# Heads' stream of the first block: from one pair at a time to turns of two pairs

### What is the reference?

```python
def hybrid_layer(x, ...):
    h = rms_norm(x, attn_pre_gain)
    u = h @ w_in
    (qa, ka, va, qb, kcb, vcb, ksb, vsb, kwb, vwb, g_nsa, g_a, g_b) = jnp.split(u, offsets, axis=-1)
    ...
    o_a = swa_sink_attention(qa, ka, va, attn_sinks)
    ...
    gates = jax.nn.sigmoid(g_nsa).reshape(b, s, B_KV_HEADS, rb, 3)
    o_b = nsa_attention(qb_raw, qb_rot, kc, vc, ks, vs, kw, vw, gates)
    mixed = jax.nn.sigmoid(g_a) * (o_a @ w_branch_a) + jax.nn.sigmoid(g_b) * (o_b @ w_branch_b)
    x = x + rms_norm(mixed @ w_out, attn_post_gain)
    ...
```

### Which lines change?

Pairs go in turns of two. TensorE issues the scores of p+2 and p+3, then a gate step, the transposes of p, two gate steps, the transposes of p+1, a gate step, and the value sums of p and of p+1. ScalarE goes: eviction of p, exponentials of p+2, eviction of p+1, exponentials of p+3; every second turn then evicts a gate tile, evicts the sums of four pairs (heads_out, which stood one pair later before) and casts the next weights. VectorE goes: maxima of p+2, normalising of p+1, maxima of p+3, normalising of p+2. The banks, buffers and the instructions themselves stay.

```diff
--- before.py
+++ after.py
@@ -917,15 +917,18 @@
 
                 pe.wait_ge(act_done, seq.at("n1.col"))
                 token_major("tm", both, TM_COLS, banks=(4, 5, 6, 7), between=cmp_out)
-                for p in range(NP):
+                for p in range(0, NP, 2):
                     if p + 2 < NP:
                         scores(p + 2)
+                        scores(p + 3)
                     gate_step(2 * p)
                     turn(p)
                     gate_step(2 * p + 1)
-                    if p:
-                        weigh(p - 1)
-                weigh(NP - 1)
+                    gate_step(2 * p + 2)
+                    turn(p + 1)
+                    gate_step(2 * p + 3)
+                    weigh(p)
+                    weigh(p + 1)
                 for r in range(8):
                     a, b = 2 * (r % 2), 2 * (r % 2) + 1
                     if r >= 2:
@@ -1555,19 +1558,22 @@
                                    scale=token_rs[:, t:t + 1]).then_inc(act_done, seq.step())
                     act.activation(gate[:, t, :], psum[:, 4 + t, GATE_C:TM_COLS], ACT.Exp, scale=minus_token_rs[:, t:t + 1]) \
                         .then_inc(act_done, seq.step(f"tm.e{t}"))
-                for p in range(NP):
-                    if 1 < p + 1 < NP:
-                        exps(p + 1)
+                for p in range(0, NP, 2):
                     evict(p)
-                    if p == 1:
+                    if p + 2 < NP:
+                        exps(p + 2)
+                    evict(p + 1)
+                    if p + 2 < NP:
+                        exps(p + 3)
+                    if p == 0:
                         cast_weights()
-                    if p and p % 4 == 0:
-                        heads_out(p // 4 - 1)
-                    if p % 4 == 3:
+                    if p % 4 == 2:
                         n = p // 4
                         act.wait_ge(slot_used, seq.at(f"gates.t{n}"))
                         act.activation(big[:, n * T:(n + 1) * T], psum[:, 7, :], ACT.Copy) \
                             .then_inc(act_done, seq.step(f"gates.d{n}"))
+                        if n < NP // 4 - 1:
+                            heads_out(n)
                         cast_weights()
                 for k in LAST_PAIR_LAST:
                     if k == 0:
@@ -2235,18 +2241,21 @@
                 maxima(0)
                 maxima(1)
                 split_weights(1)
-                for p in range(NP):
-                    if 1 < p + 1 < NP:
-                        maxima(p + 1)
-                    normalise(p)
-                    if p == 0:
-                        dve.wait_ge(act_done, seq.at("tm.e2"))
-                        flat_gate = gate.rearrange("p t c -> p (t c)")
-                        dve.tensor_scalar(flat_gate, flat_gate, 1.0, None, ALU.add).then_inc(dve_done, seq.step())
-                        dve.wait_ge(dve_done, seq.so_far())
-                        dve.reciprocal(flat_gate, flat_gate).then_inc(dve_done, seq.step())
-                        dve.wait_ge(dve_done, seq.so_far())
-                    if p % 4 == 1:
+                normalise(0)
+                dve.wait_ge(act_done, seq.at("tm.e2"))
+                flat_gate = gate.rearrange("p t c -> p (t c)")
+                dve.tensor_scalar(flat_gate, flat_gate, 1.0, None, ALU.add).then_inc(dve_done, seq.step())
+                dve.wait_ge(dve_done, seq.so_far())
+                dve.reciprocal(flat_gate, flat_gate).then_inc(dve_done, seq.step())
+                dve.wait_ge(dve_done, seq.so_far())
+                for p in range(0, NP, 2):
+                    if p + 2 < NP:
+                        maxima(p + 2)
+                    normalise(p + 1)
+                    if p + 2 < NP:
+                        maxima(p + 3)
+                        normalise(p + 2)
+                    if p % 4 == 0:
                         split_weights(1)
                 split_weights(1)
                 for k in LAST_PAIR_LAST:
```

### Where does the old version spend its time?

How to read it: one execution, slowest core, us unless ns; L and a number is a source line. 1 busy time by engine, 2 the same in 40 slices (tenths; PEclk the granted TensorE clock), 3 DMA queues, 4 the chain that set the end, 5 groups by cost and what they waited for, 6 DMA issues and landing times.

```text
span 3550.9 us, 50016 instructions
## 1 busy us (share of the span) xinstructions
PE 3408.3 (96%) x16710; PEld 2674.1 (75%) x16710; DVE 2485.3 (70%) x3707; ACT 1888.2 (53%) x2964; POOL 379.1 (11%) x371
## 2 busy tenths in 40 slices
PE   8999999999999999999989998999999999999997
PEld 6766788787766788787778876888888676778885
DVE  6676577727677577726656547999999556579996
ACT  5666422325566422324542335888888446268885
POOL 0010100001010100001034201111111000011110
PEclk9999999999999999999999998999999999899999
DMA  4211232232211222222200007999999321189995
GB/s 163 78 43 51 75 101 95 89 100 77 78 43 54 77 95 95 92 97 86 83 30 1 7 18 260 358 364 368 358 372 386 122 72 35 42 296 371 388 382 199
DMA packets 161082, 541.88 MB, mean 153 GB/s; under 512 B 28192, under 2 KB 28192, under 8 KB 160800
## 3 DMA queue, kind: packets, MB, share of 16 engines
q1 hardware_dynamic: 141408, 510.37, 40.0%
q0 software_dynamic: 16256, 16.84, 1.4%
q10 hardware_dynamic: 3264, 12.58, 0.9%
HBM read 547.02 MB, written 34.60 MB: 164 GB/s over the span
## 4 chain that ended last, share of the span: by engine, by line
PE 87%; DVE 6%; ACT 3%; issue 2%; DMA 1%; POOL 0%; ACTq 0%; SPq 0%; POOLq 0%; DVEq 0%
PE psum L731 24%; PE psum L733 23%; PE psum L732 23%; PE psum L1031 4%; PE psum L881 2%; PE psum L913 2%; PE psum L895 1%; PE psum L1222 1%; DVE arena L2063 1%; PE psum L805 1%; PE psum L1228 1%; DMA arena<-rows_out_m 1%; PE psum L1171 1%; DVE arena L2391 1%; ACT highs L1420 1%
## 5 line engine op out<-in xcount | busy, mean ns | idle before, releaser
L2742 DVE TENSOR_TENSOR ew_r<-arena,ehigh_r 128x1024 fp32r<-128x1024 f32 x648 | 750.5, 1219 | 25.6 <-ACT ehigh_r L1887 25.2
L1420 ACT ACTIVATE highs<-ring 128x1024 fp32r<-128x1024 f32 x292 | 308.4, 1057 | 683.7 <-PE psum L733 677.9
L1887 ACT ACTIVATE ehigh_r<-arena 128x1024 fp32r<-128x1024 f32 x648 | 632.3, 1053 | 37.1 <-DVE arena L2733 24.0
L2035 DVE TENSOR_TENSOR ring_rounded<-ring,highs 128x1024 fp32r<-128x1024 f32 x292 | 358.4, 1228 | 417.6 <-ACT highs L1420 417.5
L733 PE MATMUL psum<-oab_r,ring_rounded 128*128 128x512 f32 x1424 | 563.8, 396 | 0.0
L731 PE MATMUL psum<-oab_r,highs 128*128 128x512 f32 x1360 | 558.6, 411 | 5.1 <-DVE fm_r L2255 4.3
L732 PE MATMUL psum<-h_r,highs 128*128 128x512 f32 x1232 | 484.3, 393 | 0.0
L731 PE MATMUL psum<-ehigh_r,xT_high_r 128*128 128x512 f32 x864 | 352.9, 408 | 12.9 <-issue 6.6
L733 PE MATMUL psum<-ehigh_r,xT_low_r 128*128 128x512 f32 x864 | 341.2, 395 | 0.0
L732 PE MATMUL psum<-ew_r,xT_high_r 128*128 128x512 f32 x864 | 339.6, 393 | 0.0
L731 PEld LDWEIGHTS psum<-oab_r,highs 128*128 128x128 f32 x1360 | 256.2, 188 | 92.1 <-issue 33.4
(11 more groups left out here) (383 smaller groups left out, 6249.4 us busy)
## 6 DMA issues: line engine op xcount, KB each, us to landing
arena<-in_moe_w SPq DMA_DIRECT2D x648, 512.0 KB, 5.9
ring<-in_wstream SPq DMA_DIRECT2D x312, 512.0 KB, 3.4
arena<-rows_out_m ACTq DMA_DIRECT2D x8, 1024.0 KB, 8.1
rows_in_m<-arena ACTq DMA_DIRECT2D x4, 1024.0 KB, 4.0
x<-in_xT SPq DMA_DIRECT2D x8, 256.0 KB, 7.2
result<-x SPq DMA_DIRECT2D x8, 256.0 KB, 2.1
const<-in_const SPq DMA_DIRECT2D x1, 1112.5 KB, 9.6
arena<-rows_in_m,arena POOLq DMA_INDIRECT x58, 6.4
```

Source lines behind the costliest of these rows:

```text
L1420: act.activation(highs[:, r % HIGHS, :], ring[:, r, :], ACT.Copy) \
L1887: act.activation(ehigh_r[p], ew[:, p, :], ACT.Copy).then_inc(expert_cast[mi], 1)
L2035: dve.tensor_tensor(ring_r[:, c % R, :], ring[:, c % R, :], high.bitcast(F32), ALU.subtract).then_inc(weights_split, seq.step(ch="split"))
L2742: TT(ew_r[p], ew[:, p, :], ehigh_r[p].bitcast(F32), ALU.subtract).then_inc(expert_split[mi], 1)
```

### How fast was the old version?

| | |
|---|---|
| time, median of 3 | 3549.63 us (3541.72 to 3550.85) |
| span of the profiled execution | 3550.9 us |
| granted clock, mean | 0.982 |
| TensorE busy | 3408.3 us (96%) |
| VectorE busy | 2485.3 us (70%) |
| ScalarE busy | 1888.2 us (53%) |
| GpSimd busy | 379.1 us (11%) |
| chain that ended last | TensorE 87%, VectorE 6%, ScalarE 3%, issue 2%, DMA 1% |

### Did it help?

Change in run time: -0.61%.

| | before | after |
|---|---|---|
| time, median of 4 runs each | 3546.95 us (3541.72 to 3550.85) | 3525.43 us (3523.18 to 3525.85) |
| ratio | | 0.9939, 95% interval 0.9927 to 0.9952 |
| span of the profiled execution | 3550.9 us | 3521.4 us |
| stream of pairs, first layer | 207.96 us | 197.77 us |
| stream of pairs, second layer | 210.86 us | 197.73 us |

A forecast was written before the change was run, and what follows sets the result against it. The prediction took TensorE to bound the reordered stretch. From 3549.6 us it took off 13.4 for gate-product switches and 3 for value sums to scores, and added 4 for waits: 3537 us, range 3522 to 3556.

The forecast's parts named there:

- the prediction's sum: For the whole kernel: 3549.6 - 13.4 - 3 + 4 = 3537 us.
- TensorE bounds the stream: In the reordered stretch TensorE sets the time, busy 30.00 of 30.00 us, against VectorE 23.16 and ScalarE 19.70.
- A turn saves one change into and one change out of gate products: On TensorE between gate products and small matmuls: 0.11 + 0.10 = 0.21 us a turn, 64 turns, both layers 13.4 us.
- The change from value sums to scores is halved: On TensorE, half the switches from value sums to scores go, saving an estimated 3 us.
- New waits: Scores of p+3 go out early, but their maxima queue on VectorE behind other work; put at 4 us lost.
- a loop in which the scores of p+5 need the exponentials of p+3: Through maxima, normalising and exponentials: estimated 5 to 6 us against a turn of some 6, exceeding it for the widest pairs.
- The rival: The loop ends last in most turns: 0.45 us waiting in each of 64, 29 us, so 3565 us; slower given 0.13.

### Why the gain came, and why it was larger than the prediction's sum

The kernel became 21.5 us faster (3546.95 to 3525.43 us) because TensorE, which was the limit in the stream of head pairs, changes less often between kinds of matmul, and because blocks of the same kind share one start (the part of a block's time that does not grow with its size). The two streams of pairs shortened by 10.2 us each at an equal clock, 20.4 us of the 21.5; no matmul was removed. With only the scores of two pairs put together the streams lost 11.8 us, with only the value sums put together 5.0 us, and with only the orders of ScalarE and VectorE changed the kernel took as long as before (ratio 0.9999).

The prices, from the spacing of starts on TensorE:

| | single | shared | per turn | both layers |
|---|---|---|---|---|
| start of a block of scores | 2 x 0.63 us (256 columns) | 1.06 us | 0.20 us | 12.8 us |
| start of value sums (selected with windowed) | 2 x 0.59 us (8 instructions each) | 1.03 us | 0.15 us in every second turn | 4.8 us |
| gate product to value sums | 0.32 us | 0.23 us once | 0.09 us | 5.8 us |
| first gate matmul behind scores or value sums | 0.34 us | 0.23 us once | 0.11 us | 7.0 us |
| sum before waits | | | | 30.4 us |

The waits that the new order brings take about 10 us of it: in a layer, 2.7 us ahead of transposes, 1.5 us at three blocks of scores and 0.7 us within transposes that start late. In the first layer scores fell by 4.9 us: 30 shared starts are 6.0, scores of one pair now stand ahead of the stream (0.4), and 1.5 went to the three waits.

The prediction went in these steps.

- TensorE bounds the stream, and other engines do not. Right. With only the orders of ScalarE and VectorE changed, the ratio was 0.9999 (0.9990 to 1.0009), and TensorE was busy 30.00 of 30.00 us in a stretch of the stream.
- A turn saves one change into and one change out of gate products, 0.11 + 0.10 us, 13.4 us in all. Right in kind and nearly in size: the spacings give 0.11 + 0.09 us, 12.8 us in all.
- The change from value sums to scores is halved, put at 3 us as an estimate. This is the term that was mis-sized. The price goes with each block and not with the step from value sums to scores: 0.20 us for scores, whether value sums or a gate product stand ahead of them (0.63 us for 256 columns in both cases), and 0.15 us for value sums. Together they are 17.6 us. The trace of the kernel before held it: its scores of 128, 256 and 512 columns held TensorE for 0.42, 0.63 and 1.06 us, which leaves 0.21 us that does not depend on columns. The prediction read the first gate matmul's delay behind the scores and not the scores' own duration against their size.
- New waits cost 4 us, in a loop in which the scores of p+5 need the exponentials of p+3, bare in most turns and too long for the widest pairs. The sign was right, the size too small: about 10 us. The loop did end last at the widest pairs, in three places a layer and 0.51 us each, 3 us in all. What the prediction lacked were transposes of the windowed pair that waited for its normalising on VectorE, late by 0.16 to 0.38 us in eleven places a layer.
- The rival, that this loop ends last in most turns and the kernel takes 3565 us, did not come: all waits together are about 0.16 us a turn, not 0.45.
- The sum, 12.5 us of gain, was short by 9 us: 14.6 more in shared starts and 1 outside the streams, less 6 more in waits and 0.6 in changes. Two terms were off in opposite ways and partly cancelled. The time itself, 3525.43 us, lay in the range of 3522 to 3556 us, near its lower end.

What makes a start dear is consistent with the shapes. Gate products and transposes use all 128 rows and columns, scores 64 rows by 128 columns, value sums 128 rows by 64 columns, and value sums of compressed pairs 31 rows by 64 columns. Scores behind scores shared their start in every turn in which they did not wait. Value sums of the selected and the windowed pair shared it (1.03 against 1.18 us), but those of a compressed pair behind an A pair did not: 0.59 and 0.36 us, the same as apart. And gate products went over into full-size transposes after the usual 0.23 us. The Trainium skill, page "TensorEngine Tiling (Array Packing)", section "Key Properties", says that changing the tiling mode, not just the tile, drains TensorE; the trace agrees with it in the main, with 0.09 us before value sums or scores, none before full-size transposes, and no saving where 31 rows follow 128. Transposes of compressed pairs, 128 rows by 31 columns, also came in after the usual 0.23 us, which does not fit if the shape alone sets the mode; the trace does not show the mode. One price does not come under it: a gate product behind transposes of the same full size is also followed 0.09 us later than usual. No run here separates that from the data's type.

The two merges are not additive. With the scores together and the value sums apart, the streams saved 11.8 us; with the value sums together and the scores apart, 5.0 us; with both, 20.4 us net of larger waits. Each merge alone leaves TensorE with four returns from small matmuls to gate products in two pairs. Only both together leave three, and one way in less.

The waits pass through VectorE and ScalarE in turn. With normalising put ahead of the maxima on VectorE, the late transposes disappeared, but the streams took 198.52 us a layer against 197.77: the eviction of the transposes stands behind the exponentials of the next pair on ScalarE, which wait for its maxima, and the value sums waited for the eviction instead (0.78 us at one place). In the same kernel two scalings on VectorE, some 9 us earlier, met a multiplication on GpSimd and took 1.54 us instead of 0.51, and VectorE did not wait for another engine between them and the maxima on which that place hangs. So it is shown that this order brought nothing, but not how much of the wait is the order's and how much this delay's. Other orders on ScalarE were not tried.

### What carries over to other kernels?

Where TensorE is full and alternates between kinds of small matmuls and full ones, count its visits by kind, read each block's time against its size, and take what remains at size zero as the price of the visit (from the wide blocks: the narrowest scores, 31 columns in 0.34 us, lie above the line here); group blocks of the same rows and columns so that a whole visit goes. Then look for the engine whose in-order queue gets longer behind each group, since part of the gain is given back there. For gains of about half a per cent or less, compare the changed stretch in the traces as well as the total: identical work behind the streams took 2413.5 to 2422.7 us in the profiled executions of the six kernels.

### What did the runs show of the hardware that was not expected?

- A block of scores with 64 rows has a start of 0.20 us and one of value sums with 64 columns 0.15 us, on top of 0.09 us to get there from gate products, while 128 x 128 transposes cost nothing to enter. That the start is shared inside a block shows as 1.06 us against 2 x 0.63 and 1.03 against 2 x 0.59.
- Scalings of 31 columns on VectorE went from a mean of 296 to 788 ns when normalising ahead of the maxima put them beside GpSimd's multiplication of 512 columns (1.30 us), and two of them ended 0.04 us after it. The Trainium skill, page "SBUF — State Buffer", section "Who interferes with whom", says that a tensor_scalar in a 2-port mode on VectorE and a GpSimd instruction take a shared pair of ports whole, and the second to issue blocks until the first is done; the trace agrees with blocking, 1.47 us against about 0.5, but does not show which of the two issued first or in which mode the scaling ran.
- In the second layer of the kernel before, the granted clock was 0.57 from 930 to 938 us (for the most part the lower of its two levels, 1.2 GHz), just after TensorE had waited 2 us for VectorE, and fp32r matmuls started 0.43 us apart instead of 0.23; after a like wait in the first layer of the same execution it stayed at 1.00. Such a stretch was worth 2.9 us, against 21.5 us measured here.
